# The start of a two-layer kernel: x in column pieces, gains in two parts, tables after the first turns, blank matmuls

## The edit

x is loaded in eight pieces of 256 columns, each ahead of (some beside) a weight chunk, on three semaphores in turn. The identity is loaded alone; the matrix of ones, `dist` and the decay table move to GpSimd's queue, the last two behind the sixth turned group. Only the first norm's 16 gain rows are loaded by ScalarE and transposed first; the others are loaded by GpSimd and transposed in the seventh chunk of the first block. TensorE runs four blank matmuls (512 columns of zeros, result unused) between its first waits. The first turned groups are evicted ahead of the first weight split on ScalarE and VectorE.

```diff
@@ -261,12 +261,14 @@
                         rows = a[w].rearrange("l k n -> (l k) n")[bass.ds(i * 512 + c % 4 * P, P), :]
                         chunk_in(base[name] + i, c, rows[:, c // 4 * CHUNK:(c // 4 + 1) * CHUNK])
 
-            sp.dma_start(first[:, 0:2 * P], c_first[:, 0:2 * P]).then_inc(S("first_in"), 16)
-            for t in range(NT):
-                sp.dma_start(resid[:, t, :], x_rows[:, t, :]).then_inc(S("x_in"), 16)
-            wide(0, "w_in", 0, cs=(0,))
-            sp.wait_ge(S("gains_in"), 16 * 6)
-            wide(0, "w_in", 0, cs=range(1, CPB))
+            sp.dma_start(ident, c_first[:, 0:P]).then_inc(S("first_in"), 16)
+            for c in range(CPB):
+                for j in {3: (3,), 4: (4, 5), 5: (6,), 6: (7,), 7: ()}.get(c, (c,)):
+                    cs = slice(j * 2 * P, j * 2 * P + 2 * P)
+                    if j >= 3:
+                        sp.wait_ge(S(f"x_in{j % 3}"), 16 * (j // 3))
+                    sp.dma_start(resid[:, :, cs], x_rows[:, :, cs]).then_inc(S(f"x_in{j % 3}"), 16)
+                wide(0, "w_in", 0, cs=(c,))
             with sp.Fori(1, 4) as i:
                 wide(i, "w_in", i * 512)
             run("qkr", 4, "w_in", 3072)
@@ -392,7 +394,10 @@
 
             def turn_group(u, src, j, bank, rows, evicted=0):
 
-                pe.wait_ge(S(f"{'norm_in' if u in LATE else 'rows'}{u}"), rows)
+                if u == 0:
+                    pe.wait_ge(S(f"x_in{j % 3}"), 16 * (j // 3 + 1))
+                else:
+                    pe.wait_ge(S(f"{'norm_in' if u in LATE else 'rows'}{u}"), rows)
                 if evicted:
                     pe.wait_ge(S(f"turned{u}"), evicted)
                 for k2 in range(2):
@@ -409,6 +414,8 @@
                             turn_group(u, src, j, 4 + j % 4, j // 2 + 1, max(0, j - 3))
                     if u in LATE and c == CPB - 2:
 
+                        if u == 0:
+                            pe.wait_ge(S("conv_in"), 64)
                         pe.wait_ge(S(f"diag{u}"), 1)
                         pe.matmul(ps[:, 4, 0:SEQ], ones, scale_diag, start=True, stop=True).then_inc(S(f"scale{u}"), 1)
                     if u in LATE and c == CPB - 1:
@@ -416,15 +423,35 @@
                 return side
 
 
+            def warm(n):
+
+                for _ in range(n):
+                    pe.matmul(ps[:, 3, :], temp[:, 0:P], temp[:, 0:512], start=True, stop=True)
+
+            pe.wait_ge(S("eps_ok"), 1)
+            warm(1)
             pe.wait_ge(S("first_in"), 16)
-            pe.wait_ge(S("gains_in"), 16 * 6)
-            pe.wait_ge(S("lambdas_in"), 16 * 4)
-            pe.transpose(ps[:, 0, 0:GAIN_ROWS], g_rows[0:GAIN_ROWS, 0, :], ident[0:GAIN_ROWS, 0:GAIN_ROWS])\
-                .then_inc(S("gain_t"), 1)
+            pe.wait_ge(S("mix_in"), 16)
+            pe.transpose(ps[:, 0, 0:KT], g_rows[0:KT, 0, :], ident[0:KT, 0:KT]).then_inc(S("gain_t"), 1)
+            warm(1)
+            turn_group(0, resid, 0, 4, 1)
+            warm(2)
             pe.wait_ge(S("gain_ok"), 1)
 
-
-            pairs("qk", 4, cols_block, first_side=turn_ahead(0, resid), turned=S("turned0"))
+            first_turns = turn_ahead(0, resid, 1)
+
+            def first_block(c):
+                first_turns(c)
+                if c == CPB - 2:
+                    pe.wait_ge(S("gains_in"), 16 * 9)
+                    pe.wait_ge(S("turned0"), 6)
+                    pe.transpose(ps[:, 5, 0:GAIN_ROWS], g_rows[0:GAIN_ROWS, 0, :], ident[0:GAIN_ROWS, 0:GAIN_ROWS])\
+                        .then_inc(S("gain_t"), 1)
+                if c == CPB - 1:
+                    pe.wait_ge(S("gain_ok"), 2)
+
+
+            pairs("qk", 4, cols_block, first_side=first_block, turned=S("turned0"))
             pairs("qkr", 4, cols_block)
             s1, qst, pT, on = temp[:, 0:512], temp[:, 512:768], temp[:, 1024:1536], temp[:, 1536:1792]
 
@@ -439,7 +466,7 @@
                 if pos % 4 == 1:
                     head_sum(pos // 4, 4)
                 if pos == 1:
-                    pe.wait_ge(S("conv_in"), 48)
+                    pe.wait_ge(S("conv_in"), 64)
                     for n in range(2):
                         mm = pe.transpose(ps[:, 5 + n, 0:half_conv], g_rows[0:half_conv, 1 + n, :], ident[0:half_conv, 0:half_conv])
                     mm.then_inc(S("conv_t"), 1)
@@ -789,7 +816,11 @@
 
             def squares(u, src, q, width, ready):
 
-                act.wait_ge(S(f"norm_in{u}"), ready)
+                if u == 0:
+                    for j in (2 * q, 2 * q + 1):
+                        act.wait_ge(S(f"x_in{j % 3}"), 16 * (j // 3 + 1))
+                else:
+                    act.wait_ge(S(f"norm_in{u}"), ready)
                 for t in range(NT):
                     ins = act.activation(rows_a[:, t, q * width:(q + 1) * width], src(t, q), ACT.Square,
                                          accum_out=parts[:, 4 * t + q:4 * t + q + 1])
@@ -805,14 +836,11 @@
 
             act.sem_inc(S("gate0"), 1)
             act.sem_inc(S("gate1"), 1)
-            for name, at in (("norm_mix", 0), ("norm_ffn", 16), ("attn_pre_norm_2", 32), ("ffn_pre_norm_2", 48)):
-                act.dma_start(g_rows[at:at + 16, 0, :], a[name].rearrange("l (k d) -> (l k) d", d=P)).then_inc(S("gains_in"), 16)
-            for n, name in enumerate(("q_norm", "k_norm")):
-                act.dma_start(g_rows[64 + n:65 + n, 0, :], a[name]).then_inc(S("gains_in"), 16)
+            act.dma_start(g_rows[0:16, 0, :], a["norm_mix"].rearrange("l (k d) -> (l k) d", d=P)).then_inc(S("mix_in"), 16)
+            act.wait_ge(S("gain_ok"), 1)
+            turn_group(0, 0, 4, hT, GAIN["mix"])
             split(0, 0)
-            act.wait_ge(S("gain_ok"), 1)
-            for j in range(2):
-                turn_group(0, j, 4 + j, hT, GAIN["mix"])
+            turn_group(0, 1, 5, hT, GAIN["mix"])
             for c in range(1, SLOTS):
                 split(0, c)
             act.wait_ge(S("eps_ok"), 1)
@@ -1216,6 +1244,7 @@
 
 
             dve.sem_inc(acc_freed, 1)
+            dve.memset(temp[:, 0:512], 0.0)
             for n, width in (("head", P), ("model", DM), ("one", 1), ("diff", SEQ), ("gla", SEQ / A_SCALE ** 2)):
 
                 dve.memset(eps[n], EPS * width)
@@ -1226,17 +1255,23 @@
                 ins = dve.memset(slopes2[:, h:h + 1], -(2.0 ** (-8.0 * (h + 1) / D_HEADS)) / A_SCALE)
             own(ins)
             dve.wait_ge(S("gain_t"), 1)
-            own(dve.tensor_copy(gains[:, :], ps[:, 0, 0:GAIN_ROWS]))
-
-            g_qk = gains[:, GAIN["q"]:GAIN["k"] + 1]
-            dve.tensor_scalar(g_qk, g_qk, P ** 0.5, None, ALU.mult).then_inc(S("gain_ok"), 1)
-            dve.wait_ge(S("x_in"), 16 * NT)
-            dve.sem_inc(S("norm_in0"), 4)
+            dve.tensor_copy(gains[:, 0:KT], ps[:, 0, 0:KT]).then_inc(S("gain_ok"), 1)
+            dve.wait_ge(S("gain_ok"), 1)
+            turn_group(0, 0, 4, hT, GAIN["mix"])
             split(0, 0)
-            for j in range(2):
-                turn_group(0, j, 4 + j, hT, GAIN["mix"])
+            turn_group(0, 1, 5, hT, GAIN["mix"])
             for c in range(1, SLOTS):
                 split(0, c)
+
+            first_turns = turn_ahead(0, GAIN["mix"], 2)
+
+            def first_block(k):
+                first_turns(k)
+                if k == CPB - 2:
+                    dve.wait_ge(S("gain_t"), 2)
+                    own(dve.tensor_copy(gains[:, KT:], ps[:, 5, KT:GAIN_ROWS]))
+                    g_qk = gains[:, GAIN["q"]:GAIN["k"] + 1]
+                    dve.tensor_scalar(g_qk, g_qk, P ** 0.5, None, ALU.mult).then_inc(S("gain_ok"), 1)
 
             def keep_tiles(dst, nth0):
                 def epilogue(blk, par, i):
@@ -1250,7 +1285,7 @@
 
             s1, on = temp[:, 0:512], temp[:, 1536:1792]
 
-            pairs("qk", 4, keep_tiles(tiles_a, 0), first_side=turn_ahead(0, GAIN["mix"], 2), per=1)
+            pairs("qk", 4, keep_tiles(tiles_a, 0), first_side=first_block, per=1)
             pairs("qkr", 4, keep_tiles(tiles_b, 4), per=1)
             n_cols = 8
 
@@ -1291,7 +1326,7 @@
             dve.wait_ge(acc_freed, base["va"] + 1)
             for n in range(2):
                 ahead(base["va"] + n, lambda k: head_norms(8 * n + k) if k >= 0 else None)
-            dve.wait_ge(S("dist_in"), 16)
+            dve.wait_ge(S("dist_in"), 32)
             dve.wait_ge(S("lam_exp"), 1)
             own(dve.tensor_tensor(neglam, lam[:, 1:2], lam[:, 0:1], ALU.subtract))
             own(dve.tensor_scalar(neglam, neglam, -LAMBDA_INIT, None, ALU.add))
@@ -1731,15 +1766,21 @@
         def _(pool):
             pool.sem_inc(S("hidden0"), 1)
             pool.sem_inc(S("hidden1"), 1)
+            for name, at in (("norm_ffn", 16), ("attn_pre_norm_2", 32), ("ffn_pre_norm_2", 48)):
+                pool.dma_start(g_rows[at:at + 16, 0, :], a[name].rearrange("l (k d) -> (l k) d", d=P)).then_inc(S("gains_in"), 16)
+            for n, name in enumerate(("q_norm", "k_norm")):
```

(9 more changed lines are left out.)

## The program it belongs to

```python
def rms_norm(x, g):
    xf = x.astype(jnp.float32)
    y = xf * lax.rsqrt(jnp.mean(xf * xf, axis=-1, keepdims=True) + EPS)
    return (y * g.astype(jnp.float32)).astype(x.dtype)

def hybrid_layer(x, w_in, ..., g_mix, g_ffn, w_ffn_in, w_ffn_out):
    h = rms_norm(x, g_mix)
    proj = h @ w_in
    qa, ka, va, qr, kr, vr, gr, gate_a, gate_r = jnp.split(proj, pts, axis=-1)
    ...
    x = x + merged @ w_out
    h2 = rms_norm(x, g_ffn)
    g, u = jnp.split(h2 @ w_ffn_in, 2, axis=-1)
    return x + (jax.nn.silu(g) * u) @ w_ffn_out
```

## Where the time went without the edit

| what | before |
|---|---|
| median of 3 executions | 2846.54 us (2835.55 to 2847.78) |
| profiled execution, its own time | 2845.13 us |
| its span in the profile | 2843.3 us |
| mean granted TensorE clock | 0.992 |
| TensorE busy | 2768.6 us (97%) |
| VectorE busy | 1662.2 us (58%) |
| ScalarE busy | 1324.1 us (47%) |
| HBM read | 505.31 MB, 178 GB/s over the span |
| first matmul with a weight chunk starts at | 16.40 us |

### Profiler output for the unedited kernel

One profiled execution on the slowest core, in us unless ns is written; L12 is line 12 of the kernel. 1 busy time (PEld: TensorE's weight loads), 2 busy tenths in 40 slices (PEclk: granted clock), 3 DMA queues, 4 the chain that ended last, 5 costly groups with the idle time before them and its releaser, 6 DMA issues.

```text
span 2843.3 us, 38701 instructions
## 1 busy us (share of the span) xinstructions
PE 2768.6 (97%) x13929; PEld 2327.0 (82%) x13929; DVE 1662.2 (58%) x1672; ACT 1324.1 (47%) x1551; POOL 122.6 (4%) x71
## 2 busy tenths in 40 slices
PE   7999999999999999999999999998989999999997
PEld 6887777888888888888888887777778888888886
DVE  4557654555555555555544655576576666666444
ACT  5445554544445444444444444454554444444443
POOL 0000000000000000000000000121000000000000
PEclk9999999999999999999999999999999999999999
DMA  6665555566565666666566665543456666665554
GB/s 221 186 185 163 170 164 169 172 198 212 189 185 172 187 186 181 186 189 185 192 193 192 188 179 161 171 139 107 149 155 186 186 186 183 187 186 190 194 193 141
DMA packets 233320, 508.60 MB, mean 179 GB/s; under 512 B 15765, under 2 KB 18037, under 8 KB 232212
## 3 DMA queue, kind: packets, MB, share of 16 engines
q1 hardware_dynamic: 231792, 500.36, 58.1%
q0 software_dynamic: 1312, 7.07, 0.7%
q10 hardware_dynamic: 132, 0.03, 0.0%
HBM read 505.31 MB, written 2.10 MB: 178 GB/s over the span
## 4 chain that ended last, share of the span: by engine, by line
PE 93%; DVE 3%; ACT 2%; issue 1%; DMA 1%; DVEq 0%; SPq 0%; ACTq 0%
PE ps L328 30%; PE ps L329 15%; PE ps L336 15%; PE ps L338 14%; PE ps L337 14%; ACT whi L726 1%; DVE wlo L1129 1%; PE ps L400 1%; DMA raw<-w_in 1%; PE ps L630 1%; PE ps L622 0%; PE ps L434 0%; PE ps L497 0%; ACT area_g L1061 0%; PE ps L457 0%
## 5 line engine op out<-in xcount | busy, mean ns | idle before, releaser
L1129 DVE TENSOR_TENSOR wlo<-raw,whi 128x1024 fp32r<-128x1024 f32 x952 | 1194.7, 1257 | 1098.2 <-ACT whi L726 1088.0
L726 ACT ACTIVATE whi<-raw 128x1024 fp32r<-128x1024 f32 x952 | 1008.0, 1060 | 1429.9 <-PE ps L338 715.8
L328 PE MATMUL ps<-hT,whi 128*128 128x512 f32 x3728 | 1321.5, 400 | 10.6 <-DVE hT L1177 6.1
L329 PE MATMUL ps<-hT,wlo 128*128 128x256 f32 x3728 | 1046.4, 281 | 0.0
L328 PEld LDWEIGHTS ps<-hT,whi 128*128 128x128 f32 x3728 | 702.8, 189 | 185.7 <-DVE hT L1177 7.8
L329 PEld LDWEIGHTS ps<-hT,wlo 128*128 128x128 f32 x3728 | 706.1, 189 | 0.1
L336 PE MATMUL ps<-whi,hT 128*128 128x512 f32 x1088 | 440.3, 405 | 18.5 <-DVE hT L1173 5.7
L338 PE MATMUL ps<-whi,hT 128*128 128x512 f32 x1088 | 427.9, 393 | 0.0
L337 PE MATMUL ps<-wlo,hT 128*128 128x512 f32 x1088 | 427.2, 393 | 0.0
L336 PE MATMUL ps<-whi,split_e 128*128 128x512 f32 x832 | 324.6, 390 | 0.0
L338 PE MATMUL ps<-whi,split_e 128*128 128x512 f32 x832 | 323.8, 389 | 0.0
(11 more groups left out here) (220 smaller groups left out, 1042.5 us busy)
## 6 DMA issues: line engine op xcount, KB each, us to landing
raw<-w_ffn_in SPq DMA_DIRECT2D x352, 512.0 KB, 3.7
raw<-w_in SPq DMA_DIRECT2D x304, 512.0 KB, 3.8
raw<-w_ffn_out SPq DMA_DIRECT2D x176, 512.0 KB, 4.5
raw<-w_o_ret SPq DMA_DIRECT2D x32, 512.0 KB, 4.7
raw<-w_out SPq DMA_DIRECT2D x32, 512.0 KB, 4.5
raw<-w_o SPq DMA_DIRECT2D x32, 512.0 KB, 3.7
raw<-w_o_attn SPq DMA_DIRECT2D x16, 512.0 KB, 4.6
resid<-x SPq DMA_DIRECT2D x2, 1024.0 KB, 6.4
```

What stands on the lines that cost most here:

```text
L328: pe.matmul(acc, whi[:, c % SLOTS, f], hT[:, kt, :, :], start=(kt == 0), stop=False)
L329: mm = pe.matmul(acc[:, 0:SEQ], wlo[:, c % SLOTS, f], hT[:, kt, 0, :], start=False, stop=(kt == KT - 1))
L726: act.activation(whi[:, c % SLOTS, :], raw[:, c % SLOTS, :], ACT.Copy).then_inc(hi_ready, 1)
L1129: dve.tensor_tensor(wlo[:, c % SLOTS, :], raw[:, c % SLOTS, :], whi[:, c % SLOTS, :].bitcast(F32), ALU.subtract).then_inc(lo_ready, 1)
```

## Timing with the edit

Run time stayed within half a per cent, down by 0.31%.

| what | before | after |
|---|---|---|
| median of 20 executions | 2836.22 us (2828.88 to 2851.02) | 2829.18 us (2820.13 to 2836.09) |
| ratio, 95% interval | | 0.9969 (0.9955 to 0.9984) |
| span of the profiled execution | 2843.3 us | 2832.6 us |
| mean granted TensorE clock | 0.992 | 0.992 |
| first product with a weight chunk starts at | 16.40 us | 11.33 us |

The change makes the kernel faster by 0.31% (0.16 to 0.45%, over all executions of both), about 8.8 us; the two medians lie 7.04 us apart. The first three executions of the kernel before, which the prediction had, gave 2846.54; twenty give 2836.22.

What follows compares the result with a forecast made beforehand. The prediction took TensorE, busy for 97% of the span, to bound the kernel. It summed 7.1 (earlier first product) + 1.0 (clock) - 0.2 (second gain transpose) = 7.9 us off 2846.54, thus 2838.6 us, range 2829 to 2846.

Steps and rivals of the forecast that it cites:

- first term: Start of the kernel, up to the first product with weights: starts near 9.3 us instead of 16.40, a gain of 7.1 us.
- clock term: First 18 matmuls: 1.9 us are lost while TensorE is cold; blank matmuls should save perhaps half, 1.0 us.
- The first product starts near 9.3, a gain of 7.1 us: Kernel start: first weight chunk lands at 6.0 to 7.5 us, then 1.06 of rounding and 1.23 of low part follow.
- It lands 11.07 us later, because 2 MB of x stand ahead of it: Kernel before: first weight chunk, issued at 2.15 us, waits 11.07 us behind 2 MB of x in the same queue.
- The low part of x drops off the chain: Chain to the first product: the low part of x, 0.84 us before, no longer counts, since x is turned ahead.
- The blanks save perhaps half of 1.9, as waits lie between them: Kernel start: blank matmuls win back 1.0 us of the 1.9 us lost while TensorE is cold.
- The second gain transpose adds 0.2: Around the row scale: its idle TensorE time stays, and the second gain transpose costs 0.2 us more.
- The rest comes no later than now: Remaining loads after the start: six more megabytes at 382 GB/s are in before TensorE asks for them.
- the late tables move nothing: Tables loaded later than before: no effect on the time.
- the feared slower kernel: First blocks: x in 1 KB runs and the tables starve TensorE by over 8 us, 2852 us; slower had chance 0.02.
- The level, "7.9 us off 2846.54, thus 2838.6": Whole kernel: 7.9 us off the earlier time of 2846.54 us gives 2838.6 us, 0.28% faster.
- the likeliest case: Whole kernel: time within 0.5% of the kernel before, chance 0.87; faster by over 0.5% had 0.11.

## Review

### Why the gain came near the prediction while its steps and its level missed

The main cause of the measured gain is an earlier and warmer start. The first product with weights comes 5.07 us sooner (16.40 to 11.33 us) and runs at TensorE's full pace from the first matmul (31 in 5.1 us against 18), so that the product that closes the first block's row scale starts 6.94 us sooner. That needs both the new load order (x in column pieces between the weight chunks) and the rest (early gains, evictions ahead of the split, late tables): the order alone gave 2.39 us there, the rest alone 1.41, both 5.60, and the blank matmuls the remaining 1.34.

- **What bounds the kernel, and where the prize lies: right.** TensorE is busy for 97% of the span, and the prediction looked for the whole gain before the end of the first block and summed it to 7.9 us. The traces show 6.94 there, and the timed ratio 8.8 (4.5 to 12.8, from the interval times 2836.22). That the sum came so near is in part luck: its first term was 2.0 us too large and its clock term 0.9 too small, and the two misses pull against each other.
- **"The first product starts near 9.3, a gain of 7.1 us": wrong, and the step that failed.** It took the landing of the first weight chunk (forecast 6.0 to 7.5 us) plus the split's 1.06 and 1.23 as the path. The landing was right, 6.36 us, though no run shows the share that it gave to latency; but the chunk no longer ended last, and ScalarE took it only at 8.87. The chain had moved to the turned x: one blank matmul, the gain transpose, another blank (1.61 to 5.91 us), the first turn, ScalarE's table load of 1.28 us, the eviction of its high and its low part (0.85 and 0.88), and the low part of the weights (1.23). The table load had been hidden before, done at 5.1 us while ScalarE waited for the first chunk; with the eviction as ScalarE's first work it stands behind the turn. With a small copy on ScalarE ahead of its wait, which takes the load early, the first product came at 10.05. With the blanks left out it came at 9.92. The gain of this term was 5.07, not 7.1.
- **"It lands 11.07 us later, because 2 MB of x stand ahead of it": in part.** With the same 2 MB ahead, but the tables late and no chunk held back for the gains, the first weight chunk landed at 11.27 and 10.62 us in two runs, and not at 13.22. So 2 to 2.6 us of that wait were something else, most likely the tables.
- The Trainium skill, "ScalarE: Activation LUTs", section "What ACT_TABLE_LOAD costs", puts the load at about 1283 ns, and the trace agrees (1.28 us). The page adds about 1380 ns of draining for a switch of sets; here the next activation starts at 8.14, right where the load ends (6.85 + 1.28), so this first load of the program shows no such part. Nor does the second one, ahead of the square root: the instruction before it ends at 33.15, it runs from 33.16 for 1.28, and the next starts at 34.46. The trace decides: 1.28 us is the whole price of either.
- **"The low part of x drops off the chain": wrong.** VectorE makes it at 9.10, before the low part of the weights at 9.97, and both stand on the chain. The order of the two is the changed program's own, in plain sight of the diff; only the first turned group is evicted ahead of the weight split, the second behind it.
- **"The blanks save perhaps half of 1.9, as waits lie between them": mis-sized.** They brought the full 1.9: from 1.6 to 6.9 us TensorE was busy for 5.29 us with blanks, gain transpose and first turn, and by the first product it ran at full pace. Against the same kernel without the blanks they bring even 2.75, as the stretch at the lower pace lasts 6.0 us there and 4.4 in the kernel before. But they also stood 1.41 us in the way of the first turn: with the blanks alone taken out, the product that closes the row scale came at 37.16 and not at 35.82. The prediction counted the pace and left the price in the first term.
- The Trainium skill, "TensorE: Matmul & The Clock Gate", section "What's actually happening", knows two levels, 1.2 and 2.4 GHz. The durations agree: a 512-column matmul takes 0.63 us early and 0.40 later, and such a matmul with its 256-column partner takes a step of 0.64 us early and 0.35 later. The granted clock of the profile reads 1.00 over both at the start, because the trace has no clock record yet: the first one, at full clock, stands at 20.8 us in the kernel before and at 6.9 in the changed one, and in the kernel before the durations fall just there. So at the start only the durations tell it. Later in a run, with x put back ahead of the weights, a stretch of 3.3 us with 12 matmuls reads 0.52, and the next with 21 reads 1.00.
- **"The second gain transpose adds 0.2": right.** It is a matmul of 0.23 us at 36.33, and the products behind the row scale go on 6.76 us ahead of before instead of 6.94.
- **"The rest comes no later than now": right; "the late tables move nothing": open.** With 348 to 360 GB/s TensorE was never short, and the feared slower kernel, starved by the pieces of x and the tables, did not come. (Its 2852 us is not what 8 us of starving give, which is 2846.6; it would take 13.4.) The tables were never moved alone, and the landings above speak against "nothing". The start is near the edge, though: with the start 1.28 us earlier still, a weight chunk landing at 13.75 us became the wait, and 0.42 of the 1.28 were lost.
- **The level, "7.9 us off 2846.54, thus 2838.6": wrong, in its term 2846.54.** Measured were 2829.18, at the very edge of the range of 2829 to 2846. The measured 0.31% is within the 0.5% of the likeliest case; the baseline was off: three executions had given a median of 2846.54, twenty gave 2836.22, 10.3 us less. Of the 9.5 us between forecast and measurement these are 10.3; the other way go 0.9, as the median fell by 7.04 us and not by 7.9. The forecast time even lies above what the unchanged kernel takes. The range allowed for the spread it saw, 12 us, and the real one is 22 us. What can make such a spread is told in the last section.

### What to carry to other kernels

A first product has several waits side by side, here weights, gains and the turned input, and shortening one uncovers the next: cost each of them to its own end before taking the longest away. A part that pays little alone (1.41 us, 2.39 us) can still be needed. When the order of an engine's first instructions changes, look what else was hidden in its old wait, a table load above all. Blank matmuls pay for themselves if the engine would be cold (here 1.3 us net), but each that stands ahead of a real instruction delays it. To judge a change of a few microseconds, use a mark inside the trace just behind it, then follow the lead from chunk to chunk to the end, and know first how far two executions of one kernel lie apart: three of them put the baseline 10 us off here.

### What the runs showed of the hardware

The matmuls of a block with weights come in a steady stream, one pair after the other. Such a stream has two lengths of step, and a long undisturbed section keeps to one of them from beginning to end. In blocks whose matmuls alternate between 512 and 256 columns, the time from one weight chunk used up to the next (the semaphore events of the trace, 16 matmuls) is either 2.773 or 2.827 us, in every one of seven traces; blocks with 512-column matmuls only showed one length. There are four such sections, of 7, 21, 5 and 21 blocks of eight chunks. Which length a section takes differs from trace to trace, with the granted clock at 1.00 in both:

| kernel | first layer's first blocks | first feed-forward | second layer's first blocks | second feed-forward | chunks at 2.827 | span | span less 0.0534 us for each |
|---|---|---|---|---|---|---|---|
| before | 2.773 | 2.827 | 2.773 | 2.827 | 340 | 2843.3 | 2825.1 |
| after | 2.827 | 2.773 | 2.827 | 2.827 | 266 | 2832.6 | 2818.4 |
| new load order alone | 2.773 | 2.773 | 2.773 | 2.773 | 4 | 2822.7 | 2822.5 |
| old load order, rest changed | 2.773 | 2.773 | 2.773 | 2.827 | 172 | 2833.0 | 2823.8 |
| after, without the blanks | 2.773 | 2.827 | 2.827 | 2.773 | 212 | 2832.7 | 2821.3 |
| after, table load early | 2.827 | 2.827 | 2.827 | 2.773 | 268 | 2834.8 | 2820.5 |
| old load order, rest changed, no blanks | 2.773 | 2.773 | 2.827 | 2.773 | 44 | 2829.3 | 2827.0 |

In the first block, where turned groups stand between the products, the length also changes within one execution: in the changed kernel a pair takes 0.347 us between the two groups at 27.23 and 30.44 us, and 0.353 between the two before.

Between 1100 and 1300 us, in the first feed-forward, the kernel before does 1134 matmuls and the changed one 1155. The kernel with the new load order alone, which has the shorter step there, does 1155 too (PE is the second number, the clock the third from the end):

```profile
1100.00:1300.00 200.00, 200.00 (x1155) 174.93 (x1154) 116.02 (x90) 88.64 (x86) 15.76 (x5) 1.00 0.65 189
```

All four sections at the longer step would cost about 435 x 0.0534 = 23 us, about the spread of the executions (22 us in twenty of the kernel before). That the steps make that spread is not shown, since each kernel has one trace; but the traced execution of the kernel before (2845.13 us, 340 longer steps) would by this estimate lie between 2827.0 and 2850.2 for none and all, and the twenty lie between 2828.88 and 2851.02.

For the change the account closes. With every longer step counted as a shorter one, the changed kernel leads the kernel before by 6.80 us when its first block is done, by 6.83 at 850 us, by 6.86 at 1600 us and by 6.78 at the last chunk. It has 74 longer steps fewer, and 74 x 0.0534 = 3.95 us; with 6.8 that is the whole difference of the two spans, 10.75. So of the 10.75 us, 6.8 are the start, and the other 3.95 belong to these steps and not to the change's own work. The 1.9 us by which the timed 8.8 passes the start's 6.94 lie inside its interval.

In the others, what is left over sits where the granted clock falls in one execution and not in the other. Such a fall stands in or right behind a stretch in which TensorE waits, and costs 1.5 to 1.8 us. With the table load early, the clock reads 0.50 from 202.1 to 205.5 us, and the chunk there takes 6.73 us against 5.15; with the old load order and no blanks, it reads 0.51 from 1633.7 to 1637.1, and the chunk takes 6.96 against 5.32. The same stretches pass without a fall in the kernel before. Near 1760 us these two kernels, and the changed one without blanks, show two falls within 12 us where the kernel before shows one, and lose 1.3 to 1.6 us of their lead. That is why their gain by the last column is less than their gain at the product that closes the row scale: 4.7 for 7.80 us, -1.8 for 1.41 and 3.8 for 5.60.

What chooses the step was not found; that the change shifts the choice can't be ruled out by these runs, but nothing in them asks for it.
